# Reordering the start of an eight-core pooling/spatial-gating encoder: order of the fourth x transfer, of the v matmuls and of the first w_s set-up work

## The edit

The fourth sub of x is loaded through SyncE's queue, behind the first three, and no longer through GpSimd's. The v matmuls of tile 0 run as the first halves of all four subs and then the second halves, with the transposition of the third sub ahead of all of them and that of the fourth between the first halves of subs 2 and 3. The third sub's copy into `hT` moves from VectorE to ScalarE, and the square of the fourth sub ahead of the copy of the second. There is one warm-up matmul less at the very start, the fills become 6, 4 and 1 where there were 1 and 2, and the matmul that spreads `b_s` goes behind the second transposition. The transposition of the second sample sub goes ahead of `wsum`, and its scaling ahead of `gu(0, 0)`.

```diff
--- before.py
+++ after.py
@@ -269,8 +269,8 @@
 
         set_act = sig("set_act", ["tails"])
         psq = sig("psq", PREP)
-        hT_sb = sig("hT_sb", [(0, 0), (0, 1), (0, 3), "h"])
-        hTd_sb = sig("hTd_sb", [(0, 2), (1, 0), (1, 1)])
+        hT_sb = sig("hT_sb", [(0, 0), (0, 1), (0, 2), (0, 3), "h"])
+        hTd_sb = sig("hTd_sb", [(1, 0), (1, 1)])
         n_sb = sig("n_sb", [(0, 1), (0, 2), (0, 3), (1, 0), (1, 1), (1, 0, "f"), (1, 1, "f")] + V[6:])
         halo_sb = sig("halo_sb", FIRST_G)
         a_sb = sig("a_sb", A)
@@ -354,7 +354,7 @@
 
 
         EMPTIED = {"g0": lambda: grow_sb[0], "g1": lambda: grow_sb[1], "bs": lambda: b2_sb["bs"],
-                   "wsum": lambda: b2_sb[3], "tails": lambda: set_act["tails"], "tr": lambda k: hTd_sb[k] if k in ((0, 2), (1, 0), (1, 1)) else hT_sb[k],
+                   "wsum": lambda: b2_sb[3], "tails": lambda: set_act["tails"], "tr": lambda k: hTd_sb[k] if k in ((1, 0), (1, 1)) else hT_sb[k],
                    "v": lambda t, s: n00_sb[0] if (t, s) == (0, 0) else n_sb[(t, s, "f") if t == 1 else (t, s)],
                    "a": lambda *k: a_sb[k], "ga": lambda *k: ga_sb[k],
                    "gb": lambda *k: gb_sb[k], "u": lambda *k: gu_sb[k], "z": lambda *k: zb_sb[k],
@@ -403,7 +403,7 @@
             def v_part(ti, s, h):
                 t, b = tiles[ti], bank_of["v", ti, s]
                 if ti == 0:
-                    pe.wait_ge(*(hTd_sb if s == 2 else hT_sb)[0, s])
+                    pe.wait_ge(*hT_sb[0, s])
                 landed(win_in[C_V // P + 2 * h])
                 for kc in range(8):
                     ins = pe.matmul(out=b[:, h * 256:(h + 1) * 256], lhsT=t.hT[:, kc, s * P:(s + 1) * P],
@@ -526,7 +526,7 @@
 
 
             pe.wait_ge(*set_dve["ones"])
-            for i in range(4):
+            for i in range(3):
                 b = bank("warm", i, at=i)
                 pe.matmul(out=b[:, 0:P], lhsT=ones[:, :], rhs=ones[:, :], start=True, stop=True)
             for h in range(2):
@@ -535,24 +535,25 @@
                     pe.wait_ge(*grow_in[0])
                 pe.matmul(out=b[:, :], lhsT=ones[0:1, :], rhs=grow[:, h * 512:(h + 1) * 512], start=True,
                           stop=True).then_inc(*set_ps.inc("g%d" % h))
+            pe.wait_ge(*set_dve["s_ones"])
+            pe.wait_ge(*set_pool["identb"])
+            transposes((0, 0), 6, 6)
+            transposes((0, 1), 4, 7)
+            for s in range(4):
+                bank("v", 0, s, at=s)
+            fill(bank_of["v", 0, 3], 1)
             b = bank("bs", at=4)
             pe.wait_ge(*bs_in[0])
             pe.matmul(out=b[:, :], lhsT=ones[0:1, :], rhs=row0, start=True, stop=True).then_inc(*set_ps.inc("bs"))
-            pe.wait_ge(*set_dve["s_ones"])
-            pe.wait_ge(*set_pool["identb"])
-            transposes((0, 0), 1, 6)
-            transposes((0, 1), 2, 7)
-            for s in range(4):
-                bank("v", 0, s, at=s)
+            transposes((0, 2), 0, 6)
             v_part(0, 0, 0)
-            transposes((0, 2), 0, 6)
             v_part(0, 1, 0)
             v_part(0, 2, 0)
+            transposes((0, 3), 0, 7)
+            v_part(0, 3, 0)
             v_part(0, 0, 1)
-            transposes((0, 3), 0, 7)
             v_part(0, 1, 1)
             v_part(0, 2, 1)
-            v_part(0, 3, 0)
             v_part(0, 3, 1)
             turn[0] = 4
             gb(0, 0)
@@ -564,10 +565,10 @@
             pe.wait_ge(*hTd_sb[1, 0])
             v_part(1, 0, 0)
             v_part(1, 0, 1)
+            transposes((1, 1), 0, 2)
             b = bank("wsum", at=3)
             pe.wait_ge(*set_dve["WT0"])
             pe.matmul(out=b[:, :], lhsT=ones[:, :], rhs=WT32, start=True, stop=True).then_inc(*set_ps.inc("wsum"))
-            transposes((1, 1), 0, 2)
             turn[0] = 4
             fold(0)
             b = bank("tails")
@@ -763,8 +764,9 @@
             square((0, 1))
             square((0, 2))
             evict((0, 0))
+            square((0, 3))
             evict((0, 1))
-            square((0, 3))
+            evict((0, 2))
             evict((0, 3))
             square((1, 0))
             v_apply(0, 1)
@@ -1016,12 +1018,11 @@
                                 in_=bank_of["g%d" % h,][:, :]).then_inc(*grow_sb.inc(h))
             dve.wait_ge(*grow_sb[1])
             scale((0, 0))
+            scale((0, 1))
+            scale((0, 2))
+            scale((0, 3))
             dve.wait_ge(*set_ps["bs"])
             dve.tensor_copy(out=B2.rearrange("p g i -> p (g i)"), in_=bank_of["bs",][:, :]).then_inc(*b2_sb.inc("bs"))
-            scale((0, 1))
-            scale((0, 2))
-            evict((0, 2))
-            scale((0, 3))
             v_stats(0, 0)
             v_stats(0, 1)
             dve.wait_ge(*v_nm[0, 0])
@@ -1031,10 +1032,10 @@
             v_stats(0, 3)
             scale((1, 0))
             evict((1, 0))
+            scale((1, 1))
             gu(0, 0)
             dve.wait_ge(*cons_in[0])
             dve.memset(WT32v[64:128, :, 0:64], 0.0).then_inc(*set_dve.inc("WT0"))
-            scale((1, 1))
             gu(0, 1)
             evict((1, 1))
             v_stats(1, 0)
@@ -1213,7 +1214,6 @@
             pool.wait_ge(*set_dve["neghalf"])
             pool.wait_ge(*grow_in[0])
             load_win(C_V)
-            load(xbuf(("p", 0, 3))[:, :], xp_d[3 * P:4 * P, :], x3_in)
             load_win(C_V + 256)
             load_win(C_GB)
             load(xbuf(("p", 1, 0))[:, :], xs_d[0:P, :], xs_in[0])
@@ -1222,12 +1222,12 @@
             prep((0, 1))
             load(xs1, xs_d[P:2 * P, :], xs_in[1])
             prep((0, 2))
+            prep((0, 3))
             pool.wait_ge(*grow_sb[1])
             load(cons, cons_d[:, :], cons_in)
             load(pc, pc_d[:, :], pc_in)
             load_wit(0)
             load(xhalo, xh_d[:, :], halo_in)
-            prep((0, 3))
             v_stats(0, 0)
             v_stats(0, 1)
             prep((1, 0))
@@ -1335,6 +1335,7 @@
 
             for s in range(3):
                 load_x(("p", 0, s))
+            sp.dma_start(out=xbuf(("p", 0, 3))[:, :], in_=xp_d[3 * P:4 * P, :]).then_inc(*x3_in.inc(0))
             sp.wait_ge(*wb_in[0][0])
             sp.dma_start(out=lnr[:, 0:DP], in_=lng_d.partition_broadcast(P)).then_inc(*lng_in.inc(0))
             sp.dma_start(out=lnr[:, DP:2 * DP], in_=lnb_d.partition_broadcast(P)).then_inc(*lnb_in.inc(0))
```

## What the kernel has to compute

```python
def _layer(x, prev_pool, pos0, sgu_chunk, ...):
    h = _rmsnorm(x, norm_g)
    proj = h @ w_in                                   # (B, L, 4608)
    a, g_a, u, v, g_b, r_a, r_b = jnp.split(proj, idx, axis=-1)
    pa = _pool_mix(a, prev_pool, pos0)                # trailing means, windows 2/4/8/16
    pa = einsum('blgc,gcd->blgd', pa, w_pool) * pool_scale
    y_a = (silu(g_a) * pa) @ w_a
    v_hat = _layernorm(v, ln_g, ln_b)
    y_b = (silu(g_b) * _spatial_gate(u, v_hat, w_s, b_s, sgu_chunk)) @ w_b
    merged = sigmoid(r_a) * y_a + sigmoid(r_b) * y_b
    return x + merged @ w_o, a, v_hat                 # then a final _rmsnorm
```

## Where the time went without the edit

| what | value |
|---|---|
| median of 3 runs | 801.7 us (801.66 to 802.07) |
| the profiled execution's own time | 802.55 us |
| its span, slowest core | 800.8 us (cores 798.7 to 800.8) |
| PE busy | 787.5 us, 98% |
| DVE busy | 493.5 us, 62% |
| ACT busy | 273.9 us, 34% |
| POOL busy | 130.7 us, 16% |
| chain that ended last, by engine | PE 96%, DMA 2%, issue 1% |

### Its profile

One profiled execution on the slowest core, in us unless ns is written; L12 is line 12 of the kernel. 1 busy time (PEld: TensorE's weight loads), 2 busy tenths in 40 slices (PEclk: granted clock), 3 DMA queues, 4 the chain that ended last, 5 costly groups with the idle time before them and its releaser, 6 DMA issues.

```text
span 800.8 us, 12727 instructions; the slowest of 8 cores (798.7 to 800.8 us)
## 1 busy us (share of the span) xinstructions
PE 787.5 (98%) x3940; PEld 386.2 (48%) x4007; DVE 493.5 (62%) x799; ACT 273.9 (34%) x464; POOL 130.7 (16%) x305
## 2 busy tenths in 40 slices
PE   8999999999999999999999999999999999999997
PEld 4765458444444444444444444444444444444443
DVE  4688447667555855476555855477545856477435
ACT  4453224343314343242414333342423333242222
POOL 5673202220102000210103000210103000220002
PEclk9999999999999999999999999999999999999999
DMA  8999874640131403150241403241141402344002
GB/s 181 202 149 173 183 152 93 245 158 2 39 120 73 139 10 72 78 176 36 28 132 52 158 1 70 90 159 52 27 133 53 158 2 53 105 107 157 1 0 114
DMA packets 50158, 78.72 MB, mean 98 GB/s; under 512 B 31888, under 2 KB 32016, under 8 KB 49837
## 3 DMA queue, kind: packets, MB, share of 16 engines
q1 hardware_dynamic: 44688, 60.83, 24.8%
q0 software_dynamic: 5296, 16.92, 12.6%
q10 hardware_dynamic: 109, 0.16, 0.1%
HBM read 66.93 MB, written 18.50 MB: 107 GB/s over the span
## 4 chain that ended last, share of the span: by engine, by line
PE 96%; DMA 2%; issue 1%; DVE 0%; POOL 0%; ACT 0%; DVEq 0%; POOLq 0%; ACTq 0%
PE ps L421 58%; PE ps L502 14%; PE ps L484 7%; PE ps L492 7%; PE ps L634 6%; PE ps L409 2%; DMA Win<-w_in 1%; PE ps L458 1%; PE ps L439 0%; DMA mg<-norm_g 0%; PE ps L399 0%; PE ps L469 0%; POOL stats L1182 0%; ACT junk L842 0%; DVE xr L986 0%
## 5 line engine op out<-in xcount | busy, mean ns | idle before, releaser
L421 PE MATMUL ps<-hT,Win 128*128 128x512 bf16 (+1 forms) x2221 | 478.7, 368 | 2.7
L421 PEld LDWEIGHTS ps<-hT,Win 128*128 128x128 bf16 x2272 | 221.1, 98 | 238.1
L959 DVE TENSOR_TENSOR SL<-ps,SL 128x512 f32<-128x512 f32 (+1 forms) x72 | 47.7, 662 | 141.4 <-PE ps L484 141.3
L1153 POOL TENSOR_SCALAR stats<-stats 128x1 f32<-128x1 f32 (+1 forms) x102 | 23.2, 228 | 598.3 <-ACT junk L664 278.0
L502 PE MATMUL ps<-Wo,mg 128*128 128x512 bf16 (+1 forms) x505 | 109.9, 376 | 0.8
L729 ACT ACTIVATE SL<-ps 128x512 f32<-128x512 f32 (+1 forms) x72 | 41.3, 573 | 146.2 <-PE ps L421 133.5
L502 PEld LDWEIGHTS ps<-Wo,mg 128*128 128x128 bf16 x520 | 50.9, 98 | 59.6
L979 DVE TENSOR_TENSOR xr<-ps,xr 128x512 f32<-128x512 f32 (+1 forms) x69 | 46.7, 681 | 44.8 <-PE ps L502 41.3
L484 PE MATMUL ps<-fa,Wa 128*128 128x512 bf16 x256 | 65.7, 379 | 0.0
L492 PE MATMUL ps<-s_bf,Wb 128*128 128x512 bf16 x255 | 65.6, 379 | 0.1
L732 ACT ACTIVATE SU<-ps 128x512 f32<-128x512 f32 (+1 forms) x72 | 41.3, 573 | 62.0 <-PE ps L421 61.9
(11 more groups left out here) (124 smaller groups left out, 551.8 us busy)
## 6 DMA issues: line engine op xcount, KB each, us to landing
xr<-xp SPq DMA_DIRECT2D x63, 512.0 KB, 8.1
yp<-xr SPq DMA_DIRECT2D x31, 512.0 KB, 2.7
Win<-w_in POOLq DMA_DIRECT2D x16, 512.0 KB, 14.6
Wo<-w_o POOLq DMA_DIRECT2D x2, 1024.0 KB, 13.4
Wa<-w_a POOLq DMA_DIRECT2D x4, 256.0 KB, 24.5
Wb<-w_b POOLq DMA_DIRECT2D x4, 256.0 KB, 26.3
xr<-xs SPq DMA_DIRECT2D x2, 512.0 KB, 7.0
ys<-xr SPq DMA_DIRECT2D x2, 512.0 KB, 3.2
```

The lines of the kernel that those rows point to most:

```text
L421: ins = pe.matmul(out=b[:, 0:t.cols], lhsT=win_w(kc, c0), rhs=t.hT[:, kc, :], start=(kc == 0), stop=(kc == 7))
L959: dve.tensor_tensor(out=sa, in0=bank_of["ya", ti, j][:, 0:n], in1=sa, op=ALU.mult).then_inc(*ma_sb.inc((ti, j)))
```

## Measured

The edit hardly moved the run time (+0.31%).

The changed kernel takes 804.28 us (median of 7 runs, 803.76 to 805.88), the kernel before 801.7 us (7 runs, 801.53 to 802.3): ratio 1.0031, 95% interval 1.0021 to 1.004. It is slower by 2.6 us. The profiled execution of the changed kernel is the fastest of its seven (803.76 us), that of the kernel before was above its median (802.55 against 801.7 us), so the two spans differ by only 1.1 us.

A forecast was written before the change was run, and what follows sets the result against it. The prediction took TensorE, busy for 98% of the span, as the bound, through the end of tile 0's v stage. That end unchanged and a 0.38 us wait removed gave -0.4 us: 801.2 us, range 799.8 to 802.5 us.

The forecast's parts named there:

- sum of -0.4 us: Whole kernel: v stage of tile 0 ends where it did, and the second sample sub's wait of 0.38 us goes.
- The first v part at the full rate: Start of tile 0's v stage: longer fills keep TensorE busy, so the first eight matmuls give back 1.0 us.
- The transfer shared with the first weights: Before the v stage: the fourth sub of x shares the DMA engines and holds the first weights back about 1 us.
- The first part's start: Tile 0's v stage: its first part was put at 15.9 us.
- The new stall at the fourth sub: Tile 0's v stage: TensorE waits for the fourth sub's copy, 1.02 us plus hand-offs, say 1.2 us.
- the stage's sum: Tile 0's v stage from 15.9 us: three parts 2.6, transposition 0.45, stall 1.2, five parts 4.35, ending at 24.5 us.
- the comparison: End of tile 0's v stage: new end of 24.5 us set against the old 24.49 us, so no change there.
- The second sample sub's transposition ahead of the w_s set-up matmul: At the second sample sub: its earlier transposition takes out a wait of 0.38 us.
- The strongest way to slower: Fourth sub's transfer takes half the DMA engines' time, holding first weights to 17.5 us: 803.0 us; slower by over 0.2%, 0.07.

## Afterwards

### Why the prediction was wrong

The prediction was 801.2 us, within 799.8 to 802.5 us; measured were 804.28 us against 801.7 us. (Its sum of -0.4 us gives 801.3 us.) The main cause of the 2.6 us is the new order of the v matmuls: the first half of the fourth sub stands right behind that sub's own transposition and ahead of all second halves, so TensorE waits for the fourth sub's x and for ScalarE's copy. With that one part put back at its old place the changed kernel took 802.37 us, and the order alone, made in the kernel before, took 804.25 us beside 802.14 us. The wait for the copy is 1.27 us on each of the eight cores.

The parts are best read as a chain of kernels. The fourth x through SyncE's queue alone: 803.96 us, +2.0 against the runs of the kernel before taken with it (801.93 us). That transfer and more fills (matmuls whose result nobody uses): 801.89 us, the 2.0 given back. All of the change but the place of the fourth sub's first half: 802.37 us. All of it: 804.28 us. The fills of that second kernel do not stand in quite the same places as the change's. So the transfer's price was real, fills can pay for it, and the order was left to pay for.

Point by point:

- The first v part at the full rate, worth 1.0 us: right in kind. Its eight matmuls went from 1.87 to 1.03 us on the slowest core, 0.84 us like for like (the prediction set 1.87 against a start-to-start 0.87). The slow level reached further than that part: with fills added to the kernel that had only the transfer moved, the first part went from 1.87 to 1.03 us and the next 24 matmuls on one core from 4.25 to 3.02 us, and the kernel gained 2.1 us. This did not upset the sum, which had all eight parts at the full rate; in the profiled execution of the changed kernel they ran at it.
- The transfer shared with the first weights, holding them back by about 1 us: right in kind and size. With the transfer moved alone the first part started 1.3 us later on the mean of the cores, and TensorE waited 1.7 us for the weights where it had waited 0.2. These weights took 11.0 us from issue to landing on the mean; in the kernel with only the order changed, issued at the same time (3.5 us), they took 9.7 us. The Trainium skill, "DMA: Bandwidth & Descriptors", section "Queues, rings and completion order", says that each DMA engine serves the queues it has work for in turn, a packet at a time; the later landing agrees with it.
- The first part's start, put at 15.9 us: 15.27 us on the slowest core of the profile, 14.7 us on the mean. The 15.9 us was counted on from a core whose weights had been issued late, as below.
- The new stall at the fourth sub, put at 1.2 us: right, 1.27 us.
- The step that failed in the stage's sum: the stage was to last 8.6 us from its first part on and lasted 10.0 (15.27 to 25.27). The three parts ahead of that stall were taken to run without a gap. The fourth sub's square stands in ScalarE's order ahead of the second sub's copy, and on the slowest core ScalarE stood 3.52 us until that x had landed, 12.45 us after its issue. TensorE waited 0.94 us for the copy behind it, the largest piece of the 1.4 us. Six of eight cores had such a wait, up to 1.28 us. Moving the square back took this wait away and gained nothing (804.52 us): TensorE then waited for the fourth sub's transposition instead, 0.56 us on the slowest core. The sum had no term for when the fourth sub would be ready; it only had one for its copy.
- The step that failed in the comparison: the end of the new stage, 24.5 us, was set against the end of the old one, 24.5 us, on the slowest core of one profiled execution. That core's first weights had been issued at 5.34 us, where the seven others had theirs issued between 3.06 and 4.54 us, because the small transfer of norm_g that GpSimd waits for was late; the mean end of the stage over the cores was 23.2 us. In none of the other seven profiled executions, of whatever kernel, did a core issue them later than 4.02 us. That execution took 802.55 us and the median is 801.7 us. So a stage that ended at 24.5 us on the slowest core already belonged to a run slower by about 0.85 us (802.55 - 801.7). GpSimd in the profile before, core 0 and then core 2, the slowest:

```profile
3.06 0.73 POOL L1135 DMA_DIRECT2D Win<-w_in  x1 [1.30 <-DMA mg<-norm_g]
...
5.34 0.73 POOL L1135 DMA_DIRECT2D Win<-w_in  x1 [3.57 <-DMA mg<-norm_g]
```

- The second sample sub's transposition ahead of the w_s set-up matmul, worth 0.38 us: wrong as it stood. The wait for the copy went, and a wait of 0.38 us for the tile that VectorE zeroes came with nothing between to cover it; between the two sample parts it took 4.33 us instead of 4.16. Undone alone, the time did not move (804.26 us). The gain hung on the v order: with the fourth sub's first half put back, four of eight cores had no wait for the tile, and on three of them, the slowest included, this stretch took 3.67 us.
- The strongest way to slower was put at 803.0 us, by a transfer that holds the first weights to 17.5 us; slower by over 0.2% had a chance of 0.07. The weights were late by 1.3 us and not by that much (the first part started at 15.27 us on the slowest core), and the time came out higher than 803.0 us through the order.

As an estimate from these numbers, for the slowest core of the profile: stage end 25.27 instead of 24.5 us (+0.8), sample part +0.2 instead of -0.4 (+0.6), and the baseline 0.85 us too good, in all 2.25 us. That puts the predicted 801.2 at 803.4 us, near the profiled 803.76 us. The 0.5 us from there to the median have no trace of their own, as no core of that execution lost its clock.

A clock that falls makes single cores later still. In the kernel with ScalarE's square of the fourth sub put back, the granted clock on one core fell to 0.50 behind its waits, 1.2 instead of 2.4 GHz, and 40 matmuls took 6.19 us instead of 4.53. The Trainium skill, "TensorE: Matmul & The Clock Gate", section "HAM oscillation — how this bites in real kernels", tells of a kernel whose waits for DMA put TensorE back to the slow level so that the next stretch starts cold; the traces agree in kind, with waits of 0.38, 0.56 and 1.27 us in a row on that core, though most cores with the same waits kept their clock. This is not what makes the 2.6 us. In the changed kernel 3 of 56 core spans have a mean clock of 0.997 or less, in two of its seven runs; the 805.88 us run has its slowest core, 804.0 us, at 0.997, but the five runs without such a core took 803.76 to 804.48 us. With the fourth sub's first half put back, 7 of 88 core spans have such a clock and the kernel was still 1.9 us faster. In 35 runs of the kernel before it is 1 of 280.

What stays open: why the fourth x, issued at 2.45 us, lands so differently on the cores (ScalarE starts on it between 11.7 and 15.0 us in one execution), and how much the changed kernel would take with only the transfer put back; that was not tried. Nor is it shown why some cores lose their clock behind such waits and others do not.

### What to carry to other kernels

Before a matmul group is moved next to the transposition that feeds it, add up that transposition's whole chain (landing, square, scale, transposition, copy) and count the independent work left between; here three groups of 0.87 us covered 1.27 us, and without them between, the kernel took 1.9 us more. In an engine that works in order, an instruction that waits for a transfer holds everything behind it, so look for what stands behind it before giving the transfer a new queue. Where the slowest of several cores is the metric, take the end of a stage before from all cores and the median run, not from the one slow core of one profile.

### What the runs showed of the hardware that was not expected

- A transfer of 512 KB issued 1.4 us behind the first of its queue took 12.45 us to land, and on the mean of the cores ScalarE could start on it only 0.9 us earlier than from its old place behind 512 KB of weights in GpSimd's queue (14.0 against 14.9 us), while it held back those weights by more than that.
- Eight fills of TensorE instead of three, work that nobody uses, were worth 2.1 us of 802: on six of eight cores the first eight matmuls of real work then took 1.03 to 1.09 us instead of 1.87, on one 1.23, and on the one that had waited 2.5 us still 1.87. Without the added fills the granted clock reads 1.00 in that stretch of the profile, with them too on seven cores, at both rates (1.87 and 1.03 us for the same eight matmuls); only the durations show it. In these traces a fall to 0.50 is recorded only where matmuls had run at the full rate before.
- The same fall came behind short waits: with the fourth sub's first half put back, two cores fell to 0.50 behind waits of 0.79 and 0.95 us for weights, and 24 matmuls then took 4.5 us instead of 2.8; the other six, with waits of 0 to 0.6 us for weights there, kept their clock.
